# Moving the on-chip tensors to multiples of 256 bytes

## The chip, the cores and the metric

The kernel runs on one core of one Trainium2 chip. The metric is the device time of one execution in microseconds. Three runs of the kernel before took 1463.15, 1463.46 and 1465.36 us; the median is 1463.46 us. One further execution was recorded by the hardware profiler; its span is 1462.8 us, and every row below is from it.

## The reference, cut to what matters

The program chains two transformer blocks over 256 tokens of width 1024, all in float32.

```python
def first_block(x, ...):                  # one layer
    xn = rmsnorm(h, norm1_g)
    q_a, k_a, v_a, q_r, f_r, i_r, g_r = split(xn @ w_in)
    attn = moba_attention(q_a, k_a, v_a)  # 8 heads of 64, ALiBi
    rec  = hgrn2(q_r, f_r, i_r, g_r, ...) # gated recurrence, 4 heads of 128
    h = h + concat([attn, rec]) @ w_out
    hn = rmsnorm(h, norm2_g)
    # peer: 8 heads x top-16 of 16384 experts for each token
    qp = hn @ wq; s = qp . subkeys; top-16 of each half, then of the 256 pairs
    act = gelu(sum_d hn[t, d] * u[eidx[t, k], d])       # gathered rows of u
    h = h + sum_k gates[t, k] * act[t, k] * v[eidx[t, k]]  # gathered rows of v
    return rmsnorm(h, normf_g)

def second_block(x, c, ...):              # two layers
    # modulation: silu(c) @ ada_w + ada_b, six vectors of 1024 for each layer
    # layer 0: h = modulate(rms_norm(x)); short convolutions and an RG-LRU; w_out
    # layer 1: h = modulate(rms_norm(x)); 16-head stick-breaking attention; w_out
    # both: x + g_f * swiglu(modulate(rms_norm(x)), w_gate, w_up, w_down), D_FF = 2816
```

The gather of the peer part reads one row of `u` and one of `v`, 1024 floats each, for each of 256 tokens and 128 chosen experts.

## The kernel before, in words

Activations lie feature-major: 8 tiles of 128 features by 256 tokens (`hT`, `sq`, `xn`, `xh`). Weights come from memory in units. A unit is 128 partitions by 2048 columns (1 MB), or in the feed-forward layers 3072 columns (1.5 MB: 1024 for gate, 1024 for up, 1024 for down). SyncE issues the units in the order of the layers into `ring`, four slots in turn; a slot is loaded again once the unit in it has been used.

**The first block.** The units of the first projection (14) and the output projection (4) are multiplied straight out of `ring`. At the same time VectorE works off the modulation weights of the second block's first layer: 64 pieces of 384 KB, loaded by SyncE (the first 50 into seven places in turn, five in the arena and two in `sq`, the last 14 into the arena), summed into `ring` and the arena (L1315, L1318). Then comes the gather. GpSimd issues 512 indirect DMAs (L680), each of which brings one row of 1024 floats to each of the 128 partitions, in an order and into buffers that are written out by hand (`SEQ`, `ROW_SLOT`): 28 buffers of 1024 columns, 16 of them in the arena's `rows`, 8 in `ring` (numbers 16 to 23), 2 in `sq` (24 and 25) and 2 more in the arena (26 and 27). The buffers in `ring` and `sq` take 54 of the 512 rows, all among the first 127 issued; after that the rows go round in the arena alone. VectorE multiplies a `u` row with the tokens and sums it up (L1623); TensorE adds a `v` row into PSUM through a diagonal matrix (L2413).

**The second block.** From here most units are used as split operands: each float32 weight and activation is cut into a high part of the type fp32r and a low rest of the same type, and three products take the place of one. ScalarE copies the unit from `ring` into `whi` (L756), VectorE subtracts that from `ring` into `wlo` (L1269); for the down part of a feed-forward unit `dhi` (L787) and `dlo` (L1296). Activations are cut the same way: `xh` and `xl`, `yh` and `yl`, `fh` and `fl`. The feed-forward loop runs one unit behind the other: 48 matmuls of gate and up (L2530), then 24 of down for the unit before (L2545), while ScalarE and VectorE split the unit after. The waits are written out by hand with semaphores; nothing plans them from addresses. While the second layer's attention is waiting for other engines, TensorE runs eight matmuls of `xh` with itself twice (L2664), whose result is not used.

**Addresses.** `sb(name, shape)` (L155) places a tensor behind the one placed before it, rounded up to 32 bytes. `xn` and the arena are placed first, their stack is closed (L272), and `xh`, `second` and the split buffers are placed over the same bytes. The first tensor, `ring`, begins at byte 16,512 of each partition, which is 64 x 256 + 128. What the tensors' starts leave when divided by 256:

| tensors | bytes past a multiple of 256 |
|---|---|
| `ring`, `hT`, `sq`, `rstd`, `lnv`, `cols`, `gain` | 128 |
| `ones`, `ident`, `mcol`, `small`, `xn`, `xh`, arena, `second`, `fh`, `fl`, `yh` | 0 |
| `yl`, `dhi`, `dlo`, `xl` | 32 |
| `whi`, `wlo`, `sqh` | 64 |

`yh` and `xl` have 8 x 257 columns, since the same bytes also serve as eight tiles of 257 columns (`plain_x`), and 8224 bytes are 32 more than a multiple of 256: `yl` and what follows it begin 32 past, and what follows `xl` 64 past. `cols` has 220 columns (880 bytes, 896 with the rounding), which brings what follows it from 128 past to 0. Every tile inside a tensor begins at a multiple of 256 bytes from the tensor's start in the cases that matter here: ring slots of 2048 or 3072 columns, feature tiles of 256, rows of 1024.

Of the kernel before, what the change touches and what calls it, by code (L numbers as in the profile page):

```python
# [15 lines left out]
F32 = mybir.dt.float32  # L16
# [7 lines left out]
P = 128  # L24
D = 1024
T = 256
KT = D // P
# [124 lines left out]
def build(nc, xT, cols_d, w_d, alibi_d, masks_d, ident_d, tri_d, blk_d, sbmask_d, iota_d, subk_d, rg_d,  # L152
          u_d, v_d, out):
    with ExitStack() as ctx:
        def sb(name, shape, dt=F32):  # L155
            return ctx.enter_context(nc.sbuf_tensor(name, shape, dt))
# [16 lines left out]
        NORM = bank[7]  # L173


        ring = sb("ring", [P, RING * RING_COLS])

        def slot(g, lo, hi):
# [5 lines left out]
        rstd = sb("rstd", [P, T])  # L184
        lnv = sb("lnv", [P, T])
        cols = sb("cols", [P, NCOLS])
        ones = sb("ones", [P, P])
        ident = sb("ident", [P, P])
        mcol = sb("mcol", [P, 96])
        gain = sb("gain", [P, 4, 8])  # L190
        silc = cols[:, COL["c"][0]:COL["c"][0] + 8]
        small = sb("small", [P, 64])
        S = {}
# [1 line left out]
        ARENA = 33536  # L195
        first = ExitStack()
        xn = first.enter_context(nc.sbuf_tensor("xn", [P, KT, T], F32))
        arena = first.enter_context(nc.sbuf_tensor("arena", [P, ARENA], F32))

        def flat2(ap):  # L200

# [72 lines left out]
        second = sb("second", [P, 12544])  # L274


        plain_x = {}
        for n, shape in [(f"{n}{i}", [P, 256]) for i in (0, 1) for n in ("fh", "fl")] + \
                        [("yh", [P, KT * (T + 1)]), ("yl", [P, KT, T])] + \
                        [(f"{n}{i}", [P, 1024]) for i in (0, 1) for n in ("dhi", "dlo")] + \  # L280
                        [("xl", [P, KT * (T + 1)])] + \
                        [(f"{n}{i}", [P, 2048]) for i in (0, 1) for n in ("whi", "wlo")]:
            if n in ("xl", "yh"):
                with nc.sbuf_tensor("plain_" + n, shape, F32) as plain:
                    plain_x[n] = plain[:, :].rearrange("p (k t) -> p k t", t=T + 1)
            tensor = sb(n, shape)
            S[n] = tensor[:, :, :] if len(shape) == 3 else tensor[:, :]
        for n in ("xl", "yh"):
            S[n] = S[n][:, 0:KT * T].rearrange("p (k t) -> p k t", t=T)
        xl = S["xl"]  # L290
# [179 lines left out]
        PLAIN = {UNIT0["ffn0"]: (3, "xl"), UNIT0["qkv"]: (4, "yh"), UNIT0["ffn1"]: (5, "xl")}  # L470
# [2303 lines left out]
```

## Time and profile before

| | |
|---|---|
| runs, us | 1463.15, 1463.46, 1465.36 |
| span of the profiled execution, us | 1462.8 |
| median of the runs less that span, us | 0.7 |
| PE busy, us | 1345.0 (92%) |
| DVE busy, us | 993.6 (68%) |
| ACT busy, us | 504.0 (34%) |
| POOL busy, us | 573.9 (39%) |
| moved by DMA | 454.15 MB, 310 GB/s in the mean |

PE is TensorE's matmul, DVE VectorE, ACT ScalarE, POOL GpSimd. An engine's busy time is the union of its instructions' spans; matmuls overlap in their records, so the mean of one is longer than the distance between two starts. The chain that ended last is followed back from the last instruction: at each step to what released it, or to the instruction before it on its engine. A line (L2530) can be that of a helper that serves several callers; groups are told apart by the tensors they write and read. Many tiles of the program are views of `arena`, `ring`, `sq` or `second`, and stand under these names. The span reads in three parts: about 0 to 200 us the first block's projections, attention and recurrence; about 200 to 805 us the gather; the rest the second block, with the two feed-forward layers at about 920 to 1118 and 1270 to 1460 us.

### The profile page before, as it was taken

How to read it: one execution, taken by the hardware profiler on the slowest of the kernel's cores; microseconds unless marked ns; L12 is line 12 of the kernel's file. 1: busy time of each engine (PE TensorE's matmuls, PEld its weight loads, DVE VectorE, ACT ScalarE, POOL GpSimd, SP SyncE). 2: the span in 40 equal slices, each digit the busy share in tenths (PEclk: the TensorE clock that was granted, in tenths of full speed). 3: DMA queues.
4: the chain of work that ended last, by engine and by line, in shares of the span. 5: the costliest groups of instructions: out<-in, count | busy, mean ns of one | idle time of the engine just before them, and what ended most of it. 6: DMA issues, size and time to landing. Idle time of an engine off the chain costs nothing.

```text
span 1462.8 us, 20294 instructions
## 1 busy us (share of the span) xinstructions
PE 1345.0 (92%) x7640; PEld 1018.6 (70%) x7640; DVE 993.6 (68%) x1771; ACT 504.0 (34%) x876; POOL 573.9 (39%) x620
## 2 busy tenths in 40 slices
PE   9999999998887788777888899999999999999998
PEld 8888985544442223222332499999999997999998
DVE  5998889958485676948454477778877456554544
ACT  2222223131112113311111275544435676644442
POOL 2420277777777777777777201122220000000000
PEclk9999999999999999999999999999999999999999
DMA  9967999999999999999999757598883442355440
GB/s 384 356 226 279 378 415 418 418 419 416 419 419 421 419 419 420 420 420 419 419 420 420 293 204 284 193 337 321 323 298 123 175 149 83 124 210 184 172 172 29
DMA packets 114220, 454.15 MB, mean 310 GB/s; under 512 B 12064, under 2 KB 29616, under 8 KB 101088
## 3 DMA queue, kind: packets, MB, share of 16 engines
q0 software_dynamic: 81616, 297.84, 50.6%
q1 hardware_dynamic: 32528, 155.31, 28.6%
q8 instruction: 45, 0.74, 0.2%
q14 instruction: 31, 0.25, 0.0%
HBM read 452.06 MB, written 1.05 MB: 310 GB/s over the span
## 4 chain that ended last, share of the span: by engine, by line
PE 55%; DMA 16%; POOL 14%; issue 6%; DVE 6%; ACT 2%; SPq 0%; DVEq 0%; POOLq 0%; ACTq 0%
PE psum L2530 15%; POOL arena L680 14%; DMA arena<-v_d,arena 10%; PE psum L2113 8%; PE psum L2545 8%; PE psum L2413 6%; DMA arena<-u_d,arena 4%; PE psum L2045 3%; PE psum L2253 2%; DMA arena<-w_ada 2%; PE psum L2061 2%; PE psum L2146 1%; DVE ring L1318 1%; PE psum L2350 1%; PE psum L2391 1%
## 5 line engine op out<-in xcount | busy, mean ns | idle before, releaser
L2413 PE MATMUL psum<-arena 128*128 128x512 f32 x888 | 434.3, 616 | 93.2 <-DMA arena<-v_d,arena 90.4
L1623 DVE CUSTOM_DVE_ANT_0 arena<-arena,psum 128x1024 f32<-128x1024 f32 x227 | 273.4, 1220 | 171.3 <-DMA arena<-u_d,arena 170.6
L2413 PEld LDWEIGHTS psum<-arena 128*128 128x128 f32 x888 | 153.8, 190 | 331.9 <-DMA arena<-v_d,arena 208.2
L680 POOL DMA_INDIRECT arena<-u_d,arena x227 | 216.1, 952 | 93.2 <-issue 62.3
L680 POOL DMA_INDIRECT arena<-v_d,arena x231 | 217.2, 940 | 70.5 <-issue 58.3
L1269 DVE TENSOR_TENSOR wlo<-ring,whi 128x2048 fp32r<-128x2048 f32 x68 | 155.8, 2292 | 80.7 <-ACT whi L756 80.4
L2530 PE MATMUL psum<-xh,whi 128*128 128x256 f32 x672 | 191.8, 285 | 0.5 <-DVE wlo L1269 0.5
L2530 PE MATMUL psum<-yl,whi 128*128 128x256 f32 x672 | 190.7, 284 | 0.0
L2530 PE MATMUL psum<-xh,wlo 128*128 128x256 f32 x672 | 187.5, 279 | 0.0
L937 ACT ACTIVATE arena<-ident,arena 128x128 f32<-128x128 f32 x247 | 83.8, 391 | 233.4 <-PE psum L2413 117.8
L756 ACT ACTIVATE whi<-ring 128x2048 fp32r<-128x2048 f32 x66 | 125.7, 1904 | 19.6 <-PE psum L2113 15.2
L2530 PEld LDWEIGHTS psum<-xh,wlo 128*128 128x128 f32 x672 | 127.7, 190 | 0.0
L2530 PEld LDWEIGHTS psum<-yl,whi 128*128 128x128 f32 x672 | 127.7, 190 | 0.1
L2530 PEld LDWEIGHTS psum<-xh,whi 128*128 128x128 f32 x672 | 126.3, 188 | 0.8 <-DVE wlo L1269 0.7
L695 POOL DMA_DIRECT2D second<-w_ada x64 | 46.3, 724 | 188.8 <-DVE second L1318 109.6
L2545 PE MATMUL psum<-fh,dhi 128*128 128x256 f32 x352 | 99.3, 282 | 2.8 <-DVE fl L1883 2.8
L2545 PE MATMUL psum<-fh,dlo 128*128 128x256 f32 x352 | 99.1, 282 | 0.0
L2545 PE MATMUL psum<-fl,dhi 128*128 128x256 f32 x352 | 99.0, 281 | 0.0
L1296 DVE TENSOR_TENSOR dlo<-ring,dhi 128x1024 fp32r<-128x1024 f32 x44 | 53.9, 1225 | 61.8 <-ACT dhi L787 61.8
L787 ACT ACTIVATE dhi<-ring 128x1024 fp32r<-128x1024 f32 x44 | 46.7, 1062 | 130.6 <-PE psum L2545 130.6
L2113 PE MATMUL psum<-xh,whi 128*128 128x256 f32 x240 | 69.8, 291 | 0.0
L2545 PEld LDWEIGHTS psum<-fh,dhi 128*128 128x128 f32 x352 | 66.4, 189 | 3.5 <-issue 3.5
(348 smaller groups left out, 2405.6 us busy)
## 6 DMA issues: line engine op xcount, KB each, us to landing
ring<-w_ffn SPq DMA_DIRECT2D x44, 1536.0 KB, 6.8
second<-w_ada POOLq DMA_DIRECT2D x64, 384.0 KB, 6.6
arena<-w_ada SPq DMA_DIRECT2D x50, 384.0 KB, 8.1
ring<-w_inproj SPq DMA_DIRECT2D x14, 1024.0 KB, 9.6
ring<-w_qkv SPq DMA_DIRECT2D x12, 1024.0 KB, 4.8
ring<-w_l0in SPq DMA_DIRECT2D x10, 1024.0 KB, 6.4
arena<-w_peerq SPq DMA_DIRECT2D x7, 1024.0 KB, 9.8
sq<-w_ada SPq DMA_DIRECT2D x14, 384.0 KB, 8.2
```

Source lines behind the costliest of these rows:

```text
L680: g.indirect_dma_start(row_buffer(kind, n), None, u_d if kind == "u" else v_d, bass.IndirectOffsetOnAxis(S["idx"][:, n // SLOTS, n % SLOTS ...
L695: g.dma_start(ada2_slot[i % ADA2_RING].rearrange("p (u c) -> p u c", u=2), ada_weights(1, i)).then_inc(row_in[i % ADA2_RING], 16)
L756: a.activation(r32(S[f"whi{w_buffer(g)}"]), slot(g, 0, 2048), ACT.Copy).then_inc(w_hi, 1)
L787: a.activation(r32(S[f"dhi{j % 2}"]), slot(g, 2048, 3072), ACT.Copy).then_inc(d_hi, 1)
L937: a.activation(S["diag"][:, c % DIAGS, :], ident[:, :], ACT.Copy, scale=S["wts"][:, n // SLOTS, n % SLOTS:n % SLOTS + 1]).then_inc(diag_re ...
L1269: v.tensor_tensor(r32(S[f"wlo{w_buffer(g)}"]), slot(g, 0, 2048), S[f"whi{w_buffer(g)}"], ALU.subtract).then_inc(w_lo, 1)
L1296: v.tensor_tensor(r32(S[f"dlo{j % 2}"]), slot(g, 2048, 3072), S[f"dhi{j % 2}"], ALU.subtract).then_inc(d_lo, 1)
L1623: v.tensor_tensor_reduce(row, row, xrow[n // SLOTS], 1.0, 0.0, ALU.mult, ALU.add, S["act"][:, n // SLOTS, n % SLOTS:n % SLOTS + 1]).then_i ...
L2113: ins = t.matmul(bank[g % 2][:, b * T:(b + 1) * T], w(i, b, k), r32((hi, lo)[j][:, k, :]), start=(b == 0 and k == 0 and i + j == 0), stop= ...
L2413: ins = t.matmul(vacc[tt][:, at], S["diag"][:, c % DIAGS, :], row[:, at], start=(n % SLOTS == 0), stop=(n == LAST_PE[tt]))
L2530: ins = t.matmul(bank[g % 2][:, b * T:(b + 1) * T], r32(w[i][:, b, k, :]), r32((xh, S["yl"])[jj][:, k, :]), start=(b == 0 and k == 0 and i ...
L2545: ins = t.matmul(bank[2 + n // 2][:, 256 * (n % 2):256 * (n % 2) + 256], r32(w[i][:, n, :]), r32(S[f"{('fh', 'fl')[jj]}{u % 2}"]), start=( ...
```

## The change

Three pads and two moves. A tensor `edge` of 32 columns (128 bytes) that nothing uses is placed ahead of `ring`. `mcol` is placed between `cols` and `ones`. `gain` becomes a view of 32 columns at the arena's tail, which is made that much longer; the tensors placed over the arena later end before it. `xl` and `yh` are made 2112 columns wide (8448 bytes, 33 x 256) in place of 2056, and their views take the same columns as before. No instruction, wait or DMA is added or taken away.

```diff
+        sb("edge", [P, 32])
         ring = sb("ring", [P, RING * RING_COLS])
...
         cols = sb("cols", [P, NCOLS])
+        mcol = sb("mcol", [P, 96])
         ones = sb("ones", [P, P])
         ident = sb("ident", [P, P])
-        mcol = sb("mcol", [P, 96])
-        gain = sb("gain", [P, 4, 8])
...
-        arena = first.enter_context(nc.sbuf_tensor("arena", [P, ARENA], F32))
+        arena = first.enter_context(nc.sbuf_tensor("arena", [P, ARENA + 32], F32))
+        gain = arena[:, ARENA:ARENA + 32].rearrange("p (a b) -> p a b", b=8)
...
+        PLAIN = -(-KT * (T + 1) // 64) * 64
...
-                        [("yh", [P, KT * (T + 1)]), ("yl", [P, KT, T])] + \
+                        [("yh", [P, PLAIN]), ("yl", [P, KT, T])] + \
                         [(f"{n}{i}", [P, 1024]) for i in (0, 1) for n in ("dhi", "dlo")] + \
-                        [("xl", [P, KT * (T + 1)])] + \
+                        [("xl", [P, PLAIN])] + \
...
-                    plain_x[n] = plain[:, :].rearrange("p (k t) -> p k t", t=T + 1)
+                    plain_x[n] = plain[:, 0:KT * (T + 1)].rearrange("p (k t) -> p k t", t=T + 1)
```

Afterwards every tensor of the table above begins at a multiple of 256 bytes, but for `mcol`, which begins 128 past one.

## Rows read from the trace of the kernel before

**Rows 1.** The page: span, busy time of each engine, the chain by engine and line.
```profile
span 1462.8 us, 20294 instructions
PE 1345.0 (92%) x7640; PEld 1018.6 (70%) x7640; DVE 993.6 (68%) x1771; ACT 504.0 (34%) x876; POOL 573.9 (39%) x620
...
PE 55%; DMA 16%; POOL 14%; issue 6%; DVE 6%; ACT 2%; SPq 0%; DVEq 0%; POOLq 0%; ACTq 0%
PE psum L2530 15%; POOL arena L680 14%; DMA arena<-v_d,arena 10%; PE psum L2113 8%; PE psum L2545 8%; PE psum L2413 6%; DMA arena<-u_d,arena 4%; PE psum L2045 3%; PE psum L2253 2%; DMA arena<-w_ada 2%; PE psum L2061 2%; PE psum L2146 1%; DVE ring L1318 1%; PE psum L2350 1%; PE psum L2391 1%
```

**Rows 2.** Windows: from:to, length, busy us by engine, PE clock, DMA share, GB/s.
```profile
0.00:80.00 80.00, 73.15 (x356) 65.28 (x356) 59.87 (x82) 21.70 (x32) 25.81 (x27) 0.98 0.97 372
200.00:340.00 140.00, 135.51 (x449) 79.19 (x448) 110.30 (x287) 34.12 (x83) 105.97 (x112) 1.00 1.03 418
540.00:680.00 140.00, 112.86 (x263) 42.71 (x264) 98.45 (x247) 33.82 (x82) 105.30 (x112) 1.00 1.03 419
965.29:973.84 8.55, 8.55 (x73) 8.55 (x73) 7.06 (x8) 3.55 (x4) 2.17 (x3) 1.00 0.86 307
1309.76:1318.30 8.54, 8.54 (x74) 8.54 (x74) 4.28 (x4) 3.55 (x4) 0.00 (x0) 1.00 0.51 184
```

**Rows 3.** DMA in 200 to 340 us: packets, queue share, issues with us to landing.
```profile
DMA packets 16059, 58.53 MB, mean 418 GB/s; under 512 B 1783, under 2 KB 1783, under 8 KB 16052
...
q0 software_dynamic: 16052, 58.45, 102.4%
...
arena<-v_d,arena POOLq DMA_INDIRECT x31, 7.3
ring<-v_d,arena POOLq DMA_INDIRECT x19, 7.3
...
sq<-v_d,arena POOLq DMA_INDIRECT x6, 7.4
```

**Rows 4.** The same view of 540 to 680 us.
```profile
DMA packets 16104, 58.70 MB, mean 419 GB/s; under 512 B 1789, under 2 KB 1789, under 8 KB 16096
...
q0 software_dynamic: 16096, 58.61, 102.4%
```

**Rows 5.** DMA issues of the whole run: KB each, median us to landing.
```profile
arena<-w_ada SPq DMA_DIRECT2D x50, 384.0 KB, 8.1
...
sq<-w_ada SPq DMA_DIRECT2D x14, 384.0 KB, 8.2
```

**Rows 6.** Groups by line and form, DVE: out<-in, shapes, count, busy us, mean ns.
```profile
L1269 DVE TENSOR_TENSOR wlo<-ring,whi 128x2048 fp32r<-128x2048 f32 x68 | 155.8, 2292 | 80.7 <-ACT whi L756 80.4
L1296 DVE TENSOR_TENSOR dlo<-ring,dhi 128x1024 fp32r<-128x1024 f32 x44 | 53.9, 1225 | 61.8 <-ACT dhi L787 61.8
L1591 DVE TENSOR_TENSOR arena<-arena 128x1024 f32<-128x1024 f32 x7 | 8.6, 1232 | 0.2
L1623 DVE CUSTOM_DVE_ANT_0 arena<-arena,psum 128x1024 f32<-128x1024 f32 x227 | 273.4, 1220 | 171.3 <-DMA arena<-u_d,arena 170.6
L1623 DVE CUSTOM_DVE_ANT_0 ring<-ring,psum 128x1024 f32<-128x1024 f32 x26 | 30.9, 1218 | 6.8 <-DMA ring<-u_d,arena 6.6
```

**Rows 7.** The same view, ACT.
```profile
L756 ACT ACTIVATE whi<-ring 128x2048 fp32r<-128x2048 f32 x66 | 125.7, 1904 | 19.6 <-PE psum L2113 15.2 <-PE psum L2498 3.0 <-PE psum L2653 1.5
L787 ACT ACTIVATE dhi<-ring 128x1024 fp32r<-128x1024 f32 x44 | 46.7, 1062 | 130.6 <-PE psum L2545 130.6
L1077 ACT ACTIVATE yh<-second 128x1024 fp32r<-128x1024 f32 x1 | 1.0, 1044 | 0.0
```

**Rows 8.** The chain in order of time, one feed-forward unit: start us, us, what.
```profile
1301.21 5.71 PE psum L2530 x48
1306.91 2.84 PE psum L2545 x24
```

**Rows 9.** Timeline of PE at 1208.78 us: start us, us, what.
```profile
1208.78 1.17 PE L2664 MATMUL psum<-xh 128*128 128x256 f32 x8
1209.78 0.38 PE L2622 MATMUL psum<-second 128*128 128x256 f32 x1
```

## The prediction

> **What bounds the kernel now.** I read the page first: span, busy time by engine, and the chain that ended last [rows 1]. PE is busy 92% of the 1462.8 us, and the chain is PE for 55% of the span, DMA for 16% and POOL for 14%. The POOL and DMA parts are the issues of L680 and the landings of `v_d` and `u_d` rows: the gather. Then I read the busy time by stage [rows 2]. There are three regimes. In the first 80 us the DMA engines are busy 0.97 of the time and move 372 GB/s, with PE also at 73 of 80 us. In the gather the DMA share is 1.03 in both stretches shown, at 418 and 419 GB/s, and PE has idle time in the second (112.9 of 140 us). In the two feed-forward layers PE has no idle time at all: one unit takes 8.55 us in the first layer and 8.54 us in the second, and PE is busy for all of it, while DVE works 7.06 and 4.28 us of it and ACT 3.55.
>
> So a change of addresses can move the end in three ways only: PE's matmuls change their pace, the DMA transfers into moved tensors change theirs, or DVE or ACT change so much that they overtake PE.
>
> **What the change does to the program.** It adds and removes no instruction, DMA, wait or byte moved. Every order and every semaphore stays. Only start addresses move: `ring`, `hT`, `sq`, `rstd`, `lnv` and `cols` by 128 bytes (from 128 past a 256-byte mark to the mark), `yl`, the `d` buffers and `xl` by 224 (from 32 past), the `w` buffers and `sqh` by 448 (from 64 past); `gain` goes to the arena's tail, `mcol` ahead of `ones`. `xh`, `xn`, the arena, `second`, `fh`, `fl` and `yh` keep their addresses, all on the mark. By the arithmetic of the sizes (128 + 16,512 = 65 x 256; 896 + 384 = 5 x 256; 2112 x 4 = 33 x 256) it does what it says; I give no chance to its not doing so. Its price is therefore: what does an access on the mark cost against one off it? The trace holds both kinds side by side.
>
> **DMA.** 54 of the 512 gathered rows land in `ring` or `sq`, off the mark; all others land in the arena, on it. The stretch 200 to 340 us issues 112 rows (POOL's count in [rows 2]), 46 of them off (19 + 18 + 6 + 3; the first and the third stand in [rows 3]). The stretch 540 to 680 us also issues 112, all on. The queue moved 16,052 packets in the first and 16,096 in the second [rows 3, 4], and its share is 102.4% in both, so a packet took the same engine time: 1.024 x 16 x 140 us / 16,052 = 142.9 ns against 142.5 ns. In the first stretch rows for the arena land after 7.3 us, for `ring` after 7.3, for `sq` after 7.4 [rows 3]. If all of the 44 packets' difference (0.27% of 140 us = 0.4 us) came from the 46 rows, the 54 would give 54/46 x 0.4 = 0.45 us. I take 0 and keep 0.45 as the end of the range. In the opening stretch the modulation weights of one size go to the arena (on) and to `sq` (off): medians to landing of 8.1 and 8.2 us [rows 5]. At most that is 14 x 0.1 = 1.4 us if each were on the path and none overlapped; they do overlap others, so I take 0 and keep 1.4.
>
> **DVE.** The subtraction that makes `wlo` from `ring` (off by 128) and `whi` (off by 64) takes 2292 ns for 2048 elements, the one for `dlo` (32 off) 1225 ns for 1024; the same operation wholly inside the arena (on) takes 1232 for 1024 [rows 6]. The row product over 1024 elements takes 1220 ns on an arena row and 1218 on a `ring` row [rows 6]. So an operation on the mark is 2 to 7 ns slower for 1024 elements, if it differs at all. At 7 for each 1024: 68 x 14 + 44 x 7 = 1260 ns over the whole run, most of it under PE, with 1.5 us of slack a unit (8.55 - 7.06 in [rows 2]). I take 0 and keep a loss of 1.3 us.
>
> **ACT.** The copy into `whi` takes 1904 ns for 2048 and into `dhi` 1062 for 1024; a copy of 1024 from `second` into `yh`, both on the mark, 1044 [rows 7]. 18 ns x 44 = 0.8 us could come back, on an engine with 5 us of slack a unit [rows 2]. I take 0, and keep 0.8 as a bound.
>
> **PE.** A unit's 48 matmuls of L2530 read `xh` (on) and `yl` (32 off) against weights 64 off, and take 5.71 us on the chain, 119.0 ns each; the 24 of L2545 read `fh` and `fl` (on) against weights 32 off, 2.84 us, 118.3 ns each [rows 8]. The eight of L2664 read `xh` on both sides, on the mark, at the same 128x256 shape: they start at 1208.78 us and the next line starts at 1209.78, 125 ns each, the opening included [rows 9]. An operand on the mark is not faster. I take 0, with no loss or gain, since both kinds alternate inside one unit at one pace.
>
> **Sum.** Against the profiled execution: 1462.8 us plus 0, with bounds of 0.45 + 1.4 + 0.8 = 2.65 us below and 1.3 above. The median of the runs, 1463.46 us, lies 0.7 us over that span. Predicted: 1463.4 us.
>
> **A rule that speaks against this.** First the row: the queue's share and packets with and without rows off the mark are equal within 0.3% [rows 3, 4]. The Trainium skill, page "DMA: Bandwidth & Descriptors", section "How a descriptor splits into AXI transactions", says that a transfer that does not start on a 256-byte mark pays for the bytes between the mark and its start. By that rule the kernel would come out as the first rival below; the trace agrees with it on no row, though it does not separate the reading side of a transfer from the writing side. By the rule the time is 1459.5 us, by the rows 1463.4.
>
> **The rivals.** *A, transfers get shorter.* A packet that begins 128 bytes past a mark costs 128 bytes more. A row is 58.53 MB / 112 = 0.52 MB, 1.25 us of the queue [rows 3]; a row is 4096 bytes a partition, of which 128 more is 3.1%, 0.039 us, x 54 = 2.1 us. The 14 modulation loads into `sq` (384 KB at 372 GB/s = 1.06 us, in pieces of 384 columns or 1536 bytes, 8.3%) give 1.2 us, the 14 units of the first projection (1 MB, 2.8 us, 8192 bytes a partition, 1.6%) 0.6 us. All on the path: 3.9 us, so 1459.5 us, 0.27% faster. For: both stretches are bound by DMA. Against: with 46 of 112 rows off the mark the rate would be 0.41 x 3.1% = 1.3% lower, and it is 0.3% lower.
>
> *B, operands at one offset collide; slower.* Today `ring` lies 128 and `whi` 64 past a mark, `dhi` 32; afterwards all operands of a split start at one offset. If reading two tensors at one offset costs DVE extra, the place is the two splits of each feed-forward unit, 2.29 + 1.23 = 3.52 us of its 7.06. It decides once the splits grow by 1.49 us (42%); below that PE still ends last. At twice the time it is 3.52 - 1.49 = 2.03 us a unit over some 20 of the first layer's 22 units, 41 us, so 1504 us; in the second layer 4.28 + 3.52 = 7.80 us stays under 8.54. Against: the arena's subtraction has both operands on the mark and takes 1232 ns. For: no row has `ring` and a split buffer at one offset.
>
> *C, PE gets faster.* 256 columns at the 2.4 GHz level (the granted clock is 1.00 in all of these units) would be 106.7 ns; the matmuls take 118.3 to 119.0. If the 12 ns came from weights 32 or 64 past a mark, 72 x 12 ns x 42 units = 36 us would go, so 1427 us. Against: the eight of L2664 have everything on the mark and take no less.
>
> **How the numbers follow.** The forecast, no difference, gets 0.82; A 0.09; C 0.03; B 0.06. About 0.2% (2.9 us) is what a measurement of this kernel can tell from no change; the forecast's bounds and the spread of the runs shown (1463.15 to 1465.36) lie inside it. So faster is 0.09 + 0.03 = 0.12, the same 0.82, slower 0.06. The range takes the bounds below (2.65 us and a little) and above the 1.3 us and the highest of the runs shown: 1460.5 to 1466.4 us; it leaves the rivals out, 0.18.
>
> **What would show it.** Right: the same packets and share at 200 to 340 us; 2292 and 1225 ns for the splits, 1904 and 1062 for the copies; 8.54 us a unit. A is right if the stretch 200 to 340 us moves over 1% more packets and the gather ends 2 us sooner; B if the splits grow; C if a unit falls below 8.4 us. The prediction is wrong if any group of instructions of the same shape changes by over 2%, or the gather's end moves by over 3 us against its start.

## The result and the profile after

The kernel after takes 1467.45 us in the median (1466.78 to 1468.36), the kernel before beside it 1463.46 (1461.95 to 1465.36). The ratio is 1.0024, with a 95% interval of 1.0015 to 1.0032: slower by 4.0 us, outside the range that was forecast (1460.5 to 1466.4), and on the side that had been given a chance of 0.06.

The page of the kernel after; its lines stand two further down than before (L2530 is L2532, L2113 is L2115, L2146 is L2148):

```profile
span 1466.5 us, 20294 instructions
PE 1351.5 (92%) x7640; PEld 1023.3 (70%) x7640; DVE 992.4 (68%) x1771; ACT 504.1 (34%) x876; POOL 575.1 (39%) x620
```

Against [rows 1], PE is busy 6.5 us longer with the same 7640 matmuls, and VectorE, ScalarE and GpSimd move by at most 1.2 us. The gather is as it was. Its windows (from:to, length, busy us by engine, PE clock, DMA share, GB/s), with one unit of the second feed-forward layer as the third, answer to [rows 2]:

```profile
200.00:340.00 140.00, 135.53 (x450) 79.26 (x449) 110.40 (x288) 34.48 (x84) 106.14 (x112) 1.00 1.03 418
540.00:680.00 140.00, 112.35 (x262) 42.38 (x262) 98.38 (x249) 33.81 (x82) 105.30 (x113) 1.00 1.03 419
1313.00:1321.64 8.64, 8.64 (x75) 8.64 (x74) 4.27 (x4) 3.55 (x6) 0.00 (x0) 1.00 0.52 182
```

The DMA view of 200 to 340 us after, against [rows 3]:

```profile
DMA packets 16072, 58.58 MB, mean 418 GB/s; under 512 B 1787, under 2 KB 1787, under 8 KB 16064
...
q0 software_dynamic: 16064, 58.49, 102.3%
...
ring<-v_d,arena POOLq DMA_INDIRECT x19, 7.1
```

The groups of VectorE and ScalarE after (count, busy us, mean ns), against [rows 6, 7]:

```profile
L1271 DVE TENSOR_TENSOR wlo<-ring,whi 128x2048 fp32r<-128x2048 f32 x68 | 155.8, 2291 | 81.1 <-ACT whi L758 81.1
L1298 DVE TENSOR_TENSOR dlo<-ring,dhi 128x1024 fp32r<-128x1024 f32 x44 | 53.9, 1224 | 65.3 <-ACT dhi L789 65.3
L758 ACT ACTIVATE whi<-ring 128x2048 fp32r<-128x2048 f32 x66 | 125.6, 1903 | 20.1 <-PE psum L2115 15.6 <-PE psum L2500 3.0 <-PE psum L2655 1.5
L789 ACT ACTIVATE dhi<-ring 128x1024 fp32r<-128x1024 f32 x44 | 46.5, 1057 | 134.3 <-PE psum L2547 134.3
```

So the time is in PE. The chain of waits after, one unit (start us, us, what), against [rows 8]:

```profile
1303.30 5.76 PE psum L2532 x48
1309.06 2.88 PE psum L2547 x24
```

48 matmuls take 5.76 us in place of 5.71 and 24 take 2.88 in place of 2.84: 120.0 ns each in both. A unit takes 8.64 us where it took 8.55. No wait is involved, since the chain stays on PE and the granted clock is 1.00 in both.

Where along the run it is lost is read from the first and last start of a line (durations ns min/median/max, then first and last start us). Before, then after:

```profile
L2113 PE MATMUL psum<-xh,whi x240: 277/283/467, 844.9 to 1177.7; 128*128 128x256 f32 x120
L2530 PE MATMUL psum<-xh,whi x672: 277/282/470, 928.4 to 1451.7; 128*128 128x256 f32 x168
```

```profile
L2115 PE MATMUL psum<-xh,whi x240: 277/283/467, 844.1 to 1179.1; 128*128 128x256 f32 x120
L2532 PE MATMUL psum<-xh,whi x672: 277/283/470, 928.1 to 1455.4; 128*128 128x256 f32 x168
```

The first split product starts 0.8 us earlier after the change and the last feed-forward unit 3.7 us later, so 4.5 us are lost between the two, where the matmuls read split operands. (The 0.8 us falls where the granted clock differs: between 800 and 860 us it is 0.97 in the profiled run of before and 1.00 in that of after.) Of the 42 pairs of 48 and 24 all but about four run back to back; 38 x 0.093 us (8.640 less 8.547 from start to start) is 3.5 us, and the other split products, at 0.8 to 2 ns more for each of some 1200 matmuls, make up the rest.

The pace itself shows in the timeline of a product that runs without a break (start us, us, what). Before:

```profile
1203.81 0.28 PE L2146 MATMUL psum<-whi,xh 128*128 128x256 f32 x1
1203.93 0.28 PE L2146 MATMUL psum<-whi,xl 128*128 128x256 f32 x1
1204.05 0.28 PE L2146 MATMUL psum<-wlo,xh 128*128 128x256 f32 x1
1204.17 0.28 PE L2146 MATMUL psum<-whi,xh 128*128 128x256 f32 x1
1204.28 0.28 PE L2146 MATMUL psum<-whi,xl 128*128 128x256 f32 x1
1204.40 0.28 PE L2146 MATMUL psum<-wlo,xh 128*128 128x256 f32 x1
```

After:

```profile
1204.76 0.28 PE L2148 MATMUL psum<-whi,xh 128*128 128x256 f32 x1
1204.88 0.28 PE L2148 MATMUL psum<-whi,xl 128*128 128x256 f32 x1
1205.00 0.28 PE L2148 MATMUL psum<-wlo,xh 128*128 128x256 f32 x1
1205.12 0.28 PE L2148 MATMUL psum<-whi,xh 128*128 128x256 f32 x1
1205.24 0.28 PE L2148 MATMUL psum<-whi,xl 128*128 128x256 f32 x1
1205.36 0.28 PE L2148 MATMUL psum<-wlo,xh 128*128 128x256 f32 x1
```

Each of these matmuls has two operands: a tile of weights, 128x128, loaded ahead of it (the PEld instructions of the page), and the moving operand, 128x256. In L2146 the activations are the weights and `whi` and `wlo` the moving side; in L2113, L2530 and L2545 it is the other way round. The column to read is the start, not the duration: 0.28 us is the length of one pipelined matmul and hides the difference. After, one starts every 120 ns. Before, the steps are mostly 120 with a 110 among them. At the trace's full resolution the starts inside L2530 of before come at 118, 121, 117, 120, 123, 114 ns, over and over, 118.8 in the mean, and in L2545 at 118.35.

### The profile page after: what moved, and what is told of

Same layout as the page of the kernel before. It is cut to its first block, busy times and chain, and to the rows that moved or that the text cites. A ratio compares the mean times of both kernels' runs of the same rounds, so it can differ in the third digit from the quotient of the medians.

```text
span 1466.5 us, 20294 instructions
## 1 busy us (share of the span) xinstructions
PE 1351.5 (92%) x7640; PEld 1023.3 (70%) x7640; DVE 992.4 (68%) x1771; ACT 504.1 (34%) x876; POOL 575.1 (39%) x620
## 4 chain that ended last, share of the span: by engine, by line
PE 55%; POOL 15%; DMA 14%; DVE 7%; issue 7%; ACT 2%; SPq 0%; DVEq 0%; POOLq 0%; ACTq 0%
PE psum L2532 15%; POOL arena L682 14%; DMA arena<-v_d,arena 9%; PE psum L2115 8%; PE psum L2547 8%; PE psum L2415 6%; DMA arena<-u_d,arena 3%; PE psum L2047 3%; PE psum L2255 2%; DMA arena<-w_ada 2%; PE psum L2063 2%; DVE ring L1320 1%; PE psum L2148 1%; PE psum L2352 1%; PE psum L2393 1%
## 5 line engine op out<-in xcount | busy, mean ns | idle before, releaser
L2532 PE MATMUL psum<-xh,whi 128*128 128x256 f32 x672 | 192.1, 286 | 0.5 <-DVE wlo L1271 0.5
L2532 PE MATMUL psum<-yl,whi 128*128 128x256 f32 x672 | 190.2, 283 | 0.0
L2532 PE MATMUL psum<-xh,wlo 128*128 128x256 f32 x672 | 190.1, 283 | 0.0
L2532 PEld LDWEIGHTS psum<-xh,whi 128*128 128x128 f32 x672 | 128.9, 192 | 0.7 <-DVE wlo L1271 0.7
L2532 PEld LDWEIGHTS psum<-yl,whi 128*128 128x128 f32 x672 | 128.9, 192 | 0.1
L2532 PEld LDWEIGHTS psum<-xh,wlo 128*128 128x128 f32 x672 | 128.9, 192 | 0.0
L2115 PE MATMUL psum<-xh,whi 128*128 128x256 f32 x240 | 69.9, 291 | 0.0
```

The source lines that it names most:

```text
L2115: ins = t.matmul(bank[g % 2][:, b * T:(b + 1) * T], w(i, b, k), r32((hi, lo)[j][:, k, :]), start=(b == 0 and k == 0 and i + j == 0), stop= ...
L2532: ins = t.matmul(bank[g % 2][:, b * T:(b + 1) * T], r32(w[i][:, b, k, :]), r32((xh, S["yl"])[jj][:, k, :]), start=(b == 0 and k == 0 and i ...
```

## The experiments

The change has two separable halves: the pads behind `yh` and `xl`, which move the split operands, and everything ahead of them (`edge`, `mcol`, `gain`), which moves `ring`, `sq` and `hT`. Two runs take one half each. A third keeps the whole change but puts the weights off the mark again.

**The split pads alone.** Only `xl` and `yh` are widened; `ring` and what follows it stay 128 bytes past a mark.

```diff
+        PLAIN = -(-KT * (T + 1) // 64) * 64
-                        [("yh", [P, KT * (T + 1)]), ("yl", [P, KT, T])] + \
+                        [("yh", [P, PLAIN]), ("yl", [P, KT, T])] + \
...
-                        [("xl", [P, KT * (T + 1)])] + \
+                        [("xl", [P, PLAIN])] + \
```

> Only the pads behind yh and xl; ring, hT, sq, mcol and gain stay where they were. Theory P (the loss is PE's pace over the split operands, which the two pads change): a feed-forward unit of 72 matmuls takes 8.64 us as after the whole change, not 8.55 as before, every gap between two starts 120 ns, and the run is about 4 us slower than before (1467). Rival R (the loss comes from ring, hT, sq, or mcol and gain): 8.55 us a unit and 1463.5 us.

Measured: 1468.18 us (1467.56 to 1470.89), ratio 1.0042 [1.0029, 1.0055]. Its chain of waits:

```profile
1302.78 5.76 PE psum L2531 x48
1308.54 2.88 PE psum L2546 x24
```

The unit is that of the kernel after, and the loss is there in full.

**The other half alone.** The whole change with `PLAIN = KT * (T + 1)`, so the split operands stay 32 and 64 past.

> Only the pad ahead of ring and the moves of mcol and gain; the split buffers stay 32 and 64 bytes past a multiple of 256. Theory P: 8.55 us a unit with gaps of 114 to 123 ns, no difference to before (1463.5, within 0.1%). Rival R: about 1467 us with units of 8.55 us, the loss before 830 us. If both parts share the loss: about 1465.

Measured: 1463.28 us (1461.30 to 1464.61), ratio 0.9997 [0.9988, 1.0006]. Its chain:

```profile
1300.09 5.71 PE psum L2532 x48
1305.80 2.84 PE psum L2547 x24
```

The unit is that of before. Putting `ring` and `sq` on the mark is worth nothing that can be measured, on DMA, VectorE or ScalarE: the interval leaves at most 1.8 us of gain.

**The weights off, the rest on.** The whole change, with pads that put the `w` buffers 64 and the `d` buffers 32 past a mark; `yl` and `xl` stay on it.

```diff
+        YL, DD, XL, WW = 0, 8, 0, 16
...
-                        [("yh", [P, PLAIN]), ("yl", [P, KT, T])] + \
+                        [("yh", [P, PLAIN]), ("pad0", [P, YL]), ("yl", [P, KT, T]), ("pad1", [P, (DD - YL) % 64])] + \
...
-                        [("xl", [P, PLAIN])] + \
+                        [("pad2", [P, (XL - DD) % 64]), ("xl", [P, PLAIN]), ("pad3", [P, (WW - XL) % 64])] + \
```

> The whole change, but whi and wlo begin 64 and dhi and dlo 32 past a multiple of 256 as before; yl and xl begin at a multiple. Theory P1 (the weights' place against the moving operand sets the pace): 8.55 us a unit or less, about 1463.5 us. Theory P2 (the place of yl and xl does): 8.60 to 8.64 us a unit in the 48 matmuls, about 1467 us.

Measured: 1453.70 us (1452.06 to 1458.40), ratio 0.9941 [0.9928, 0.9955]: faster than both kernels. Its chain:

```profile
1302.10 5.44 PE psum L2535 x48
1307.54 2.84 PE psum L2550 x24
```

In this unit the 48 that read weights 64 past take 113.3 ns each, the 24 that read them 32 past 118.3. Over the run, 30 of the 39 unbroken blocks of 48 settle at 113.3 and the other nine at 117.8 (10 of 17 and 20 of 22 in the two layers), though all read the same two pairs of buffers. So a change of addresses alone changes PE's pace for one instruction of one shape, and at one set of addresses two values occur.

**The pace by itself.** A kernel of matmuls only: chains of 24 at the same shape and in the same order (high by high, high by low, low by high), each chain with the weights and the moving operand at chosen bytes. It computes nothing of the reference; what is read of it are the starts of its matmuls. No other engine works and the DMA share is 0.00 to 0.01 while the chains run, so no other traffic can set their pace.

> A kernel of its own that computes nothing of the reference: chains of 24 fp32r matmuls of 128x256 in the kernel's order (two weight tiles, two moving tiles), one chain for each pair of start offsets, weights at 0 to 8192 bytes and moving operands at 0 to 128 past a multiple of 256. Theory P: 120 ns between starts where both begin on a multiple (2880 ns a chain), about 119 in the mean at weights 64 with moving 0 and 32, and some pairs of offsets faster or slower than both; if reads of weights and moving operand collide in lines of the memory, some offset takes them apart and a chain falls towards 107 ns a matmul (2560 ns). Rival R: the same time at every pair.

Measured: the mean ns from start to start in a chain, its opening left out, grouped by distance (the weights' start less the moving operand's, modulo 256), for moving operands that start 0, 32, 64 or 128 bytes past a mark.

| distance | chains | mean ns |
|---|---|---|
| 0 | 11 | 119.4 to 119.9 |
| 32 | 5 | 118.1 to 118.7 |
| 64 | 5 | 113.55, 113.55, 113.55, 114.1 and 117.7 |
| 96 | 4 | 117.2 to 117.5 |
| 128 | 6 | 118.4 to 118.8 |
| 160 | 4 | 119.7 to 119.95 |
| 192 | 6 | 113.3 in three, 117.8 to 117.9 in three |
| 224 | 6 | 116.45 to 116.9 |
| weights 64, moving 0 (high) and 32 (low), as L2530 of before | 1 | 119.1 |
| weights 0, moving 0 (high) and 32 (low) | 1 | 119.8 |

The eleven at distance 0 have both operands on the mark, both 32, 64 or 128 past it, or weights up to 8192 bytes further on: all take the same. So the mark itself is nothing; what counts is the distance modulo 256, and 0 is among the slower ones. No chain went below 113.3. Two limits belong beside this. With the moving operand 16 past the mark the same distances gave other values (116.6 at distance 0), so the rule is shown for moving starts at multiples of 32. And distances 64 and 192 each gave two values, 64 even for one pair of addresses (117.7 once and 113.55 later, after another chain and into another PSUM bank), which the table doesn't explain.

**All weights at distance 64.** As the third run, with `d` at 64 too.

```diff
-        YL, DD, XL, WW = 0, 8, 0, 16
+        YL, DD, XL, WW = 0, 16, 0, 16
```

> As the run with the weights off the mark, but whi, wlo, dhi and dlo all begin 64 bytes past a multiple of 256, every moving operand on one. There the 48 matmuls with weights at 64 settled at gaps of 113 and 114 ns (5.44 us) in 17 of 37 units, the 24 with weights at 32 stayed at 118.2. Theory P (the distance of the weights' start from the moving operand's, within 256 bytes, sets the pace): the 24 come down to 113.3 as well, a unit to 8.16 us, and the kernel to 1440 to 1448 us. Theory Q (the gate and up part alone gained, for a reason of its own): a unit stays at 8.28, about 1452 us.

Measured: 1457.16 us (1455.03 to 1458.21), ratio 0.9956 [0.9944, 0.9967]. Its chain:

```profile
1302.96 5.65 PE psum L2535 x48
1308.62 2.83 PE psum L2550 x24
```

A miss: the forecast was a unit of 8.16 us, and the second layer's units take 8.48, 117.8 ns a matmul. It is the other value of distance 64. The `w` buffers stand where they stood in the third run and now take 5.65 in place of 5.44 us; only the addresses of `d`, which the blocks between them read, have changed. In the first layer both values occur here too: 10 of 17 unbroken blocks of 48 and 12 of 22 blocks of 24 run at 113.3; in the second, 1 of 22 and none. So the 24 can reach 113.3 at distance 64, as theory P had it, but the address pair doesn't make it certain. (The expectation's 17 of 37 units for the third run is too low; by the steps between starts it is the 30 of 39 given there.)

**All weights at distance 192.** The same edit with 48 columns for both `d` and `w`.

> The weights 192 bytes past, the moving operands on a multiple. The chains with 192 between the two starts ran at 113.3 ns three times and at 117.9 once. Theory P: units of 8.16 us where the fast pattern holds, between 1440 and 1455 us. If only 64 is a good distance: 8.5 us a unit, 1460 us.

Measured: 1455.09 us (1452.99 to 1460.24), ratio 0.9942 [0.9928, 0.9955]. The profiled execution, at 1460.24 us the slowest of its runs, has 8.48 us a unit as above. The gain against before is there, the unit again that of the slower pattern; the median lies 0.1 us above theory P's upper end, so the time alone doesn't tell the two forecasts apart.

**The moving operand off, the weights on.** `yl` and `xl` 32 past, `w` and `d` on the mark.

```diff
-        YL, DD, XL, WW = 0, 8, 0, 16
+        YL, DD, XL, WW = 8, 0, 8, 0
```

> The change with yl and xl 32 bytes past a multiple of 256 and all weights on one: of the two halves of the split buffers' move only the weights' stays. Theory P: two of three matmuls have weights and moving operand both on the mark, and the pace stays at 119.8 ns (chain with 0, 0, 0 and 32), 8.64 us a unit and about 1467 us. If the moving operands' place alone were the cause: 8.55 us and 1463 us.

Measured: 1466.81 us (1464.58 to 1467.56), ratio 1.0016 [1.0007, 1.0025], and units of 5.76 and 2.88 us. Taking only the low parts of the activations off the mark brings back none of the feed-forward pace; two of the three products of the 48 still stand at distance 0, and all three of the 24, whose `fh` and `fl` were on the mark all along.

**The pace, fine and long.** The matmul kernel again: chains of 72, weights at every multiple of 4 bytes from 0 to 252, the moving operand on the mark, and every distance run twice, with two lengths of other matmuls ahead of it.

> A kernel of its own that computes nothing of the reference: chains of 72 fp32r matmuls of 128x256, moving operands on a multiple of 256, weights at every fourth byte from 0 to 252 past one, each twice with one or three matmuls of another kind ahead. Theory P: 120 ns at 0, 113.3 at 64 and 192, others between; the pattern at one offset can differ with what runs ahead. If the lines of 16 bytes matter, offsets inside one line share a pace.

The chain of waits at distance 64, then 76 (L69 is the chain, L73 the other matmuls):

```profile
324.21 8.18 PE psum L69 x72
332.39 0.67 PE psum L73 x6
333.05 8.48 PE psum L69 x72
...
377.63 8.18 PE psum L69 x72
385.81 0.67 PE psum L73 x6
386.47 8.19 PE psum L69 x72
```

One pair of addresses at distance 64 runs 72 matmuls in 8.18 us once and in 8.48 the next time, with the same instructions and operands. What ran ahead differs, and with it the PSUM bank that is written, which alternates from chain to chain. At 76 the times are 8.18 and 8.19. The mean ns over the last 40 starts of a chain, at the two entries:

| distance | entry 1 | entry 2 |
|---|---|---|
| 0 | 120.0 | 120.0 |
| 8 | 115.55 | 115.55 |
| 32 | 118.35 | 118.33 |
| 52 | 113.35 | 120.0 |
| 64 | 113.33 | 117.78 |
| 76 | 113.33 | 113.33 |
| 88 | 116.67 | 113.33 |
| 168 | 113.35 | 120.0 |
| 192 | 117.80 | 117.78 |
| 204 | 120.0 | 123.35 |

A stream of matmuls falls into a pattern that repeats itself, and a distance can have more than one. Thirteen of the 64 distances gave different values at the two entries; as the bank changed with the entry, this series doesn't tell which of them chose. The third run speaks against the bank alone: there, blocks with the same buffers and the same bank took both paces. Of the expectation, 120 at distance 0 came, 113.3 at 64 at one entry only, and 113.3 at 192 at neither; and offsets inside one stretch of 16 bytes don't share a pace (120.0, 118.35, 115.55 and 116.65 at 0, 4, 8 and 12). Of the 64 distances, 76 alone gave 113.33 at both entries, which makes it the one to take, with 8 as a second value to test the forecast on.

**Weights at 76, weights at 8.** The whole change, with the split weights as views into one tensor each, so that they can begin 19 (or 2) columns in. Nothing else moves.

```diff
-                        [(f"{n}{i}", [P, 1024]) for i in (0, 1) for n in ("dhi", "dlo")] + \
+                        [("dd", [P, 4 * 1024 + 64])] + \
...
-                        [(f"{n}{i}", [P, 2048]) for i in (0, 1) for n in ("whi", "wlo")]:
+                        [("ww", [P, 4 * 2048 + 64])]:
...
+        for n, size in (("d", 1024), ("w", 2048)):
+            for i in (0, 1):
+                for j, part in enumerate(("hi", "lo")):
+                    at = 19 + (2 * i + j) * size
+                    S[f"{n}{part}{i}"] = S[n + n][:, at:at + size]
```

> The whole change, but the split weights (w and d, now views of one tensor each) begin 76 bytes past a 256-byte mark, the moving operands stay on it; same instructions, same work. Theory P (the pace of a split matmul follows the distance of its weights' start from its moving operand's start, and 76 was the one distance at which both entries of the fine series settled at 113.3 ns): a unit of the second feed-forward layer takes 72 x 113.3 = 8.16 us. All 4368 split matmuls at 113.3 in place of 118.8 ns would give 24 us against the kernel before; the first feed-forward layer gives some 5 us of it back, as DMA (0.86 of the time busy before) and VectorE (7.06 us of a unit) are near there: 1439 to 1448 us. Rival S (the pattern is chosen by what runs ahead, in the kernel otherwise than in the series): units of 8.48 us as at distance 64, 1454 to 1459 us. Rival W (starts off a 64-byte grid make the copies and subtractions that write the weights slower): those groups grow by over 2% and the first layer's units rise above 8.55 us.

> As the run with 76, but 8 bytes past the mark. Theory P: 115.55 ns in the fine series at both entries, so a unit of 72 x 115.55 = 8.32 us in the second feed-forward layer; 4368 x (118.8 - 115.55) = 14 us against the kernel before, less up to 3 us in the first layer: 1448 to 1453 us. Rival S: another pattern, units between 8.16 and 8.64 us and a time between 1440 and 1468 us that does not follow from the series.

Measured at 76: 1447.07 us (1445.93 to 1447.43), ratio 0.9888 [0.9873, 0.9903], the fastest version here: 16.2 us under before, 20 under after. Its chain in the second layer:

```profile
1307.16 5.44 PE psum L2537 x48
1312.60 2.72 PE psum L2552 x24
```

8.16 us a unit, as forecast from the series. At 8: 1454.29 us (1452.86 to 1455.38), ratio 0.9937 [0.9924, 0.9951]. Its chain:

```profile
1304.17 5.55 PE psum L2537 x48
1309.71 2.77 PE psum L2552 x24
```

8.32 us a unit, also as forecast; the total is 1.3 us above the forecast's 1448 to 1453. The copies and subtractions that write the weights stay within 5 ns at 76 (1909 and 2292 ns into `ww`), so rival W is out.

All 4368 split matmuls at 113.3 in place of 118.8 ns would be 24 us; 16.2 came. Part of the rest is a new bound. The chain of waits at 76 in the first feed-forward layer:

```profile
966.59 2.74 PE psum L2552 x24
969.33 0.02 issue
969.35 1.07 ACT dd L794
...
971.59 1.01 DVE second L1325
972.61 0.34 DVE second L1887
...
973.29 1.93 ACT ww L763
...
975.25 2.30 DVE ww L1276
...
977.59 5.75 PE psum L2537 x48
```

Here PE no longer sets the pace alone: once in two units the chain leaves it for the copy into `dd`, VectorE's other work, the copy into `ww` and the subtraction, and only then do the next 48 start. Two units take 16.71 us there (960.88 to 977.59) against 2 x 8.16 = 16.32 in the second layer. About eight such pairs make 3 us. The products of L2146, in which the split weights are the moving side, didn't come down either, with a moving operand that starts 76 past, where the series had it on the mark: 119.9 ns at 76, where they took 117.5 before (1.3 us on 192 matmuls, against 113.3). What is left of the difference isn't broken down further.

## Why the prediction was wrong

**DMA, VectorE, ScalarE: right.** The share of the gather's queue went from 102.4% to 102.3% and its packets from 16,052 to 16,064, far from the 1% more that rival A wanted; rows for `ring` land after 7.1 us in place of 7.3. The splits stay within 1 ns and the copies within 5. The run without the split pads bounds what `ring`, `sq` and `hT` are worth together: ratio 0.9988 to 1.0006, and rival A's 3.9 us would be 0.9973. The rule of the Trainium skill (page "DMA: Bandwidth & Descriptors", section "How a descriptor splits into AXI transactions") that was weighed there puts the extra cost on a start off a 256-byte mark; on the writing side, which is what moved here, no run shows it.

**The step that failed is the PE term, "I take 0, with no loss or gain".** In its place the runs showed 0.8 to 2 ns more from start to start on the split matmuls, about 4.5 us of loss. The term has three faults.

First, the witness. The eight of L2664 were taken as 125 ns each "the opening included", and then used as if the opening were nothing. At the trace's full resolution the first step is 170 ns; the other six are 119.3 in the mean. But the same line runs eight more with the same operands a little later, and the kernel after, where `xh` has not moved, runs them again:

```profile
1212.98 1.16 PE L2664 MATMUL psum<-xh 128*128 128x256 f32 x8
```

```profile
1210.48 1.16 PE L2666 MATMUL psum<-xh 128*128 128x256 f32 x8
```

In both of these the six steps are 118.3 in the mean. 119.3 and 118.3 lie on either side of the 118.8 of L2530, so eight matmuls in this order of tiles show neither a gain nor the loss, although both operands stand at distance 0, where the chains of 72 take 120.0. Why they don't reach 120.0 is open. Rows 9 could not carry the term in either direction.

Second, the conclusion. Even taken as a witness, "an operand on the mark is not faster" gives only that there is no gain. The text went on to "no loss", and PE got no upper bound at all, though it is the engine that sets the time in the part that changed. All bounds of the range came from DMA, VectorE, ScalarE and the spread of the runs. Had the 125 ns been kept as one end, the loss could have been up to 4368 x 6.2 ns = 27 us, and the range would have reached far past 1466.4. The sign that was to show the prediction wrong was too coarse as well: a group had to change by over 2%, and the largest change of a split product is 1.7% (L2146, 117.6 to 119.5 ns), which is enough on the engine that sets the time.

Third, the reason: "both kinds alternate inside one unit at one pace". The unit of before alternates high and low activations, but against weights that are always off the mark. No pair with both on it ran in the unit, and the relative place of the pair is what counts.

**The rivals.** B, that operands at one offset collide, asked about the relative place of two operands, which is what counts, but put it on VectorE, whose splits didn't change by more than 1 ns. The 0.06 that slower was given was B's, so that it came out slower is not to B's credit. PE at a slower pace had no rival. C saw that the 118.8 ns were not the 106.7 of the shape's 256 columns at 2.4 GHz, and that addresses were the reason for part of it. There it was right in part, as the run at 76 takes 5.5 of the 12 ns back; but the mark isn't what costs, and the change goes the other way, to distance 0.

**What is shown and what isn't.** Shown: the pads behind `yh` and `xl` carry the loss, it is in the pace of the split matmuls, the pace follows the distance between the two operands' starts modulo 256 (for moving starts at multiples of 32), and two paces can occur at one distance and one pair of addresses. What chooses between these two isn't shown; what ran ahead fits, and the PSUM bank alone doesn't. Nor is it shown what collides in the engine. The reading of the next weights against the reading of the running moving operand would fit, since only their relative place matters; no run here separates the two readings. The Trainium skill (page "TensorE: Matmul & The Clock Gate", section "Part 2: What happens when you issue a matmul") says that the two operands have read ports of their own and that loading the next weights doesn't take read bandwidth from the running matmul; 113.3 to 120.0 ns for the same two streams, by place alone, show that the two are not independent of each other in time. If it is the two readings that collide, the measurement decides against the page. The same page's section "Back-to-back issue gap" has 262 cycles for 256 columns, for a matmul without a budget for its weight load: an estimate of 109.2 ns at 2.4 GHz. The shortest pace here, with a weight load for each matmul, is 113.3.

## What to carry to other kernels

Rounding every tensor to one alignment is not neutral: it sets the distance of every weight tile from every moving tile to 0 modulo 256, which was among the slower distances for this shape (120.0 ns; 113.3 at the best). Where TensorE sets the time, read the step from start to start, not the duration, leave out the opening, and choose the distance by a short series of the kernel's own shape and order, run with more than one entry. And a bound "not faster" is half a bound: the engine that sets the time needs its upper end worked out first.

## What the runs showed of the hardware that was not expected

- One instruction of one shape at a granted clock of 1.00 takes 113.3 to 123.4 ns from start to start, by the place of its two operands, and at some places with two values.
- At one distance two paces can hold themselves up: 113.3 and 117.8 at 64, 113.35 and 120.0 at 52 and at 168. The kernels with weights at 64 and 192 spread over 3.2 to 7.3 us from run to run, the one at 76 over 1.5 in four runs. That the spread comes from the choice of pattern is not shown: one execution of each was profiled, and the kernel before spreads over 3.4 us in nine.
- VectorE and ScalarE didn't react to a start 32, 64, 76 or 128 bytes past a 256-byte mark by more than 18 ns on an operation. The DMA rows into `ring` landed after 7.3 us at 128 past and 7.1 on the mark, at the same queue share within 0.1%.
